# Decay exponents of a state-space layer: four heads by one matmul on 67 rows and one exp

**Profile.** How to read it: one execution, slowest core, us unless ns; L and a number is a source line. 1 busy time by engine, 2 the same in 40 slices (tenths; PEclk the granted TensorE clock), 3 DMA queues, 4 the chain that set the end, 5 groups by cost and what they waited for, 6 DMA issues and landing times.

```text
span 1912.2 us, 50327 instructions; the slowest of 8 cores (1902.6 to 1912.2 us)
## 1 busy us (share of the span) xinstructions
PE 1657.0 (87%) x14704; PEld 1111.3 (58%) x14704; DVE 1298.0 (68%) x2483; ACT 1306.5 (68%) x3550; POOL 512.7 (27%) x646
## 2 busy tenths in 40 slices
PE   0799999899999999999999977788888888888886
PEld 0677777766667666666666643444444444444442
DVE  2366564346666666666666664788888888888885
ACT  5577766457776766777776665667777777777774
POOL 1011110111111111111111121344545454454542
PEclk9899999999999999999999978899999999999998
DMA  8679983237877767776765679756656665566653
GB/s 229 201 207 256 269 204 96 81 75 164 161 162 160 161 149 160 162 166 154 168 141 124 134 169 212 223 157 165 157 141 154 170 164 147 142 160 171 161 138 89
DMA packets 470728, 310.94 MB, mean 163 GB/s; under 512 B 405440, under 2 KB 405696, under 8 KB 469824
## 3 DMA queue, kind: packets, MB, share of 16 engines
q1 hardware_dynamic: 470464, 307.72, 65.9%
HBM read 137.77 MB, written 71.30 MB: 109 GB/s over the span
## 4 chain that ended last, share of the span: by engine, by line
PE 62%; DVE 12%; issue 11%; ACT 10%; DMA 3%; DVEq 1%; SPq 1%; ACTq 0%; POOL 0%; POOLq 0%
PE BK L464 18%; PE BK L507 9%; PE BK L1377 8%; PE BK L1395 8%; PE QP L596 4%; PE QP L603 3%; PE QP L1435 3%; ACT QP L1499 2%; PE BK L492 2%; DVE XXc L1567 2%; PE BK L625 2%; DVE Lt L1583 1%; ACT catbf L1524 1%; DMA stg<-w_in 1%; ACT xbcT L761 1%
## 5 line engine op out<-in xcount | busy, mean ns | idle before, releaser
L464 PE MATMUL BK<-hT,w_sb 128*128 128x256 bf16 x4128 | 497.8, 275 | 24.4 <-DVE tsm L916 12.2
L464 PEld LDWEIGHTS BK<-hT,w_sb 128*128 128x128 bf16 x4128 | 389.4, 98 | 103.7 <-issue 53.8
L776 ACT ACTIVATE P<-QP,nm 128x384 bf16<-128x384 f32 (+1 forms) x512 | 290.6, 574 | 139.4 <-DVE nm L1007 138.8
L1007 DVE TENSOR_REDUCE nm<-QP 128x2 f32<-128x770 f32 (+1 forms) x256 | 243.1, 950 | 182.4 <-PE QP L603 166.3
L1499 ACT ACTIVATE QP<-QP,BI 128x128 f32<-128x128 f32 x1024 | 290.8, 385 | 3.4 <-DMA os<-ob 2.3
L507 PE MATMUL BK<-xpad,dconv 128*128 128x256 bf16 x1760 | 223.6, 284 | 40.7 <-ACT xbcT L761 35.1
L1395 PE MATMUL BK<-wo,catT 128*128 128x512 bf16 x1024 | 244.6, 383 | 5.3 <-DMA catT<-catbf 5.3
L1377 PE MATMUL BK<-wzg,hTc 128*128 128x512 bf16 x1024 | 246.7, 385 | 0.0
L1583 DVE SCALAR_TENSOR_TENSOR Lt<-QP,CBm 128x512 bf16<-128x512 f32 x256 | 176.1, 688 | 90.1 <-ACT QP L1499 88.2
L507 PEld LDWEIGHTS BK<-xpad,dconv 128*128 128x128 bf16 x1760 | 170.7, 101 | 89.1 <-issue 59.0
L761 ACT ACTIVATE xbcT<-BK,cf 128x256 bf16<-128x256 f32 x352 | 145.6, 470 | 79.9 <-PE BK L507 79.9
(11 more groups left out here) (148 smaller groups left out, 2799.8 us busy)
## 6 DMA issues: line engine op xcount, KB each, us to landing
xf<-x SPq DMA_DIRECT2D x64, 512.0 KB, 5.3
os<-ob SPq DMA_DIRECT2D x32, 512.0 KB, 3.6
oc<-os SPq DMA_DIRECT2D x32, 512.0 KB, 6.0
xr<-x SPq DMA_DIRECT2D x32, 512.0 KB, 4.7
out<-fin SPq DMA_DIRECT2D x32, 512.0 KB, 3.3
stg<-w_in SPq DMA_DIRECT2D x24, 512.0 KB, 6.0
xbcs<-xbcT SPq DMA_DIRECT2D x32, 384.0 KB, 3.1
xbc<-xbcs SPq DMA_DIRECT2D x32, 384.0 KB, 4.4
```

Source lines behind the costliest of these rows:

```text
L464: m = pe.matmul(out[:, c * 256:(c + 1) * 256].rearrange("p (a b) -> p a b", a=2), w_sb[:, kc, col + c * 128:col + (c + 1) * 128], hT[t % 3 ...
L776: ac.activation(P4[g % 3][:, (q % 2) * 2 + par, c0:384], QK[2 * (q % 2) + par][:, c0:384], AF.Exp, bias=nm[m % 2][:, h:h + 1], accum_out=d ...
L1007: dv.tensor_reduce(nm[m % 2][:].rearrange("p (a b) -> p a b", a=2)[:, :, j], QP[:, b:b + 2, c0:385], axis=mybir.AxisListType.X, op=ALU.max ...
```

**Old kernel.**

| what | before |
|---|---|
| median of 3 runs (lowest to highest) | 1917.48 us (1916.67 to 1919.35) |
| the profiled execution, its span | 1913.23 us, 1912.2 us |
| busy: PE, VectorE, ScalarE, GpSimd | 87%, 68%, 68%, 27% |
| chain that ended last: PE, VectorE, issue, ScalarE, DMA | 62%, 12%, 11%, 10%, 3% |
| busy from 1300 to 1500 us: PE, VectorE, ScalarE, of 200 us | 175.79, 171.25, 146.98 us |
| load of biasQ (1544 KB), issue to landing | 10.8 us |

**Task.**

```python
a = (dt * A)                                   # 16 heads, two directions
cs = jnp.cumsum(a, axis=-1)                    # within a chunk of 128
tril = jnp.tril(jnp.ones((CHUNK, CHUNK), dtype=bool))
L = jnp.exp(jnp.where(tril, cs[..., :, None] - cs[..., None, :], -jnp.inf))
CB = jnp.einsum('bclgn,bcsgn->bgcls', Cc, Bc)
scores = CB[:, :, None] * L
y_diag = jnp.einsum('bghcls,bcsghp->bclghp', scores, X)   # X = xh * dt
```

**Modification.** The exponent cs(l) - cs(s) + ln(dt(s)) plus the mask of each group of four heads is now one matmul with a contraction over 67 rows. The stationary operand Wc (67 x 128) holds three rows of ones, three bf16 parts of ln(dt) - cs for 16 heads, and 16 rows that tell a position's block of eight. The moving operand Rr (67 x 512 for four heads) holds three parts of cs of these heads, a selector, and the mask by blocks. The exp then is one instruction over 512 columns without a bias. The parts are made on VectorE with positions on partitions (Wp), turned by one DMA transpose for two tiles, stored in HBM, and loaded by tile with three transfers. The matmuls of the transposed sums, the spread operand AX that GpSimd made for them, C3 and BI are gone.

```diff
-    sel_d = nc.dram_tensor("sel", [128, 32 * 128], BF16, kind="ExternalInput").ap()
+    sel_d = nc.dram_tensor("sel", [64, 32 * 128], BF16, kind="ExternalInput").ap()
...
+    cs_d = nc.dram_tensor("css", [NTH, 128, 2, 128], BF16, kind="Internal").ap()
...
-    BI = sb("BI", [128, NF, 64], F32)
-    C3 = sb("C3", [128, NTH, 128], BF16)
+
+
+    Rr = [None, sb("Rr1", [128, 2, 16, T], BF16)]
+    Wc = [sb("Wc%d" % i, [128, 2, T], BF16) for i in range(2)]
...
-    AX = at("AX", [128, 2, 2, 2, 4, 32], BF16)
-    R3 = at("R3", [128, 256], F32)
+    Wp = at("Wp", [128, 4, 128], BF16)
+    Wt = at("Wt", [128, 4, 128], BF16)
+    R3 = at("R3", [128, 2, 4, 16], F32)
...
-    sel = at("sel_sb", [128, 32, 128], BF16)
+    Rr[0] = at("Rr0", [128, 2, 16, T], BF16)
...
+        sp.dma_start(out=Rr[1][3:67].rearrange("p d h s -> p (d h s)"), in_=sel_d).then_inc(s_sel, 16)
         sp.dma_start(out=biasQ[:].rearrange("p a b -> p (a b)"), in_=bq_d).then_inc(s_bq, 16)
...
             for s in range(16):
                 q = pair(t, s)
+                J = t - 1 - NF
+                if 0 <= J < NF and s == 1:
+                    sp.wait_ge(s_wp, 4 * (J + 1))
+                    sp.wait_ge(s_cst, 16 * J)
+                    sp.dma_start_transpose(out=Wt[:], in_=flat(Wp[:])).then_inc(s_wT, 16)
+                if 0 <= J < NF and s == 8:
+                    i0 = tile_of(t - 1, 0)
+                    sp.wait_ge(s_wT, 16 * (J + 1))
+                    sp.dma_start(out=cs_d[i0:i0 + 2].rearrange("u p d s -> p u d s"),
+                                 in_=Wt[:].rearrange("p (u d) s -> p u d s", u=2)).then_inc(s_cst, 16)
...
-        if own(t):
-            pe.wait_ge(s_ax, 8 * (t - NF + 1))
-            for u in range(2):
-                pe.matmul(SM[:, 128 + u * 128:256 + u * 128], ident, cb[:, B_MSK:B_MSK + 128], start=False, stop=True,
-                          skip_group_check=True)
-                for d in range(2):
-                    for part in range(2):
-                        m = pe.matmul(SM[:, 128 + u * 128:256 + u * 128], flat(AX[:, part, u, d]), (trf, trb)[d],
-                                      start=False, stop=True, skip_group_check=True)
-            m.then_inc(s_csT, 1)
...
-            ac.activation(EXp(t), cst[:, 0:128], AF.Exp).then_inc(s_ex, 1)
+            ac.activation(EXp(t), cst[:, 64:192], AF.Exp).then_inc(s_ex, 1)
...
     def dv_cs(t):
         dv.wait_ge(s_cs, t + 1)
-        if own(t):
-            dv.wait_ge(s_csT, t - NF + 1)
         dv.wait_ge(s_ex, t)
         dv.wait_ge(s_cex, t)
-        dv.tensor_copy(cst[:, 0:128], SM[:, 0:128]).then_inc(s_cc, 1)
+        if own(t):
+            dv.wait_ge(s_wp, 4 * (t - NF))
+        dv.tensor_copy(cst[:, 64:192], SM[:, 0:128]).then_inc(s_cc, 1)
         dv.wait_ge(s_cc, t + 1)
-        dv.tensor_tensor(cst[:, 128:192], SM[:, 64:128], cst[:, 0:64], ALU.subtract).then_inc(s_dd, 1)
+        dv.tensor_tensor(cst[:, 192:256], SM[:, 64:128], cst[:, 64:128], ALU.subtract).then_inc(s_dd, 1)
...
+    def wpart(p):
+
+        return Wp[:].rearrange("p b (k c) -> p k b c", k=2)[:, :, :, 3 + 16 * p:19 + 16 * p]
 
     def dv_dec(t):
         dv.wait_ge(s_cex, t + 1)
         dv.tensor_tensor(DTDp(t), dtv[:], cex[:], ALU.mult).then_inc(s_dtd, 1)
         if own(t):
             J = t - NF
-            i0 = tile_of(t, 0)
             dv.wait_ge(s_ln, J + 1)
-            dv.tensor_tensor(BI[:, J, :], dtc[:], cst[:, 0:64], ALU.subtract).then_inc(s_bi, 1)
-            c3 = C3[:, i0:i0 + 2, :]
-            csT = SM[:, 128:384].rearrange("p (a b) -> p a b", a=2)
-            r3 = R3[:].rearrange("p (a b) -> p a b", a=2)
-            dv.wait_ge(s_csT, J + 1)
-            dv.tensor_copy(c3, csT).then_inc(s_c1, 1)
-            dv.wait_ge(s_c1, J + 1)
-            dv.tensor_tensor(r3[64:128], csT[64:128], c3[64:128], ALU.subtract).then_inc(s_c2, 1)
-            dv.wait_ge(s_c2, J + 1)
-            dv.tensor_copy(c3[64:128], r3[64:128]).then_inc(s_c3a, 1)
-            dv.wait_ge(s_c3a, J + 1)
-            dv.tensor_tensor(c3[96:128], r3[96:128], c3[96:128], ALU.subtract).then_inc(s_c3, 1)
+            dv.tensor_tensor(cst[:, 0:64], dtc[:], cst[:, 64:128], ALU.subtract).then_inc(s_bi, 1)
+            both = cst[:, 0:128].rearrange("p (k b h) -> p k b h", k=2, b=4)
+            dv.wait_ge(s_bi, J + 1)
+            dv.wait_ge(s_wT, 16 * J)
+            if J == 0:
+                dv.wait_ge(s_wp0, 1)
+            dv.tensor_copy(wpart(0), both).then_inc(s_wp, 1)
+            dv.wait_ge(s_wp, 4 * J + 1)
+            dv.tensor_tensor(R3[:], both, wpart(0), ALU.subtract).then_inc(s_wp, 1)
+            dv.wait_ge(s_wp, 4 * J + 2)
+            dv.tensor_copy(wpart(1), R3[:]).then_inc(s_wp, 1)
+            dv.wait_ge(s_wp, 4 * J + 3)
+            dv.tensor_tensor(wpart(2), R3[:], wpart(1), ALU.subtract).then_inc(s_wp, 1)
...
-    def po_ax(t):
-        po.wait_ge(s_alo, t + 1)
-        if t == NF:
-            po.wait_ge(s_axz, 1)
-        po.wait_ge(s_csT, t - NF)
-        for part, av in ((0, ahi), (1, alo)):
-            for d in range(2):
-                a3 = av[:].rearrange("p (u d h) -> p u d h", u=2, d=2)[:, :, d, :]
-                po.tensor_copy(AX[:, part, :, d, 0, d * 16:d * 16 + 16], a3).then_inc(s_ax, 1)
-                po.tensor_copy(AX[:, part, :, d, 2:4, d * 16:d * 16 + 16],
-                               a3.unsqueeze(2).to_broadcast([128, 2, 2, 16])).then_inc(s_ax, 1)
...
-        po.memset(AX[:].rearrange("p a b c d e -> p (a b c d e)"), 0.0).then_inc(s_axz, 1)
+        po.wait_ge(s_cb, 16)
+        po.tensor_copy(Wp[:], cb[:, B_MSK:B_MSK + 128].unsqueeze(1).to_broadcast([128, 4, 128])).then_inc(s_wp0, 1)
...
-                if s == 12 and t < NS and own(t):
-                    po_ax(t)
...
+        sp_cs(i)
         sp.dma_start(out=flat(xbc[b][:]), in_=xbc_d[i]).then_inc(s_lx[b], 16)
         sp.dma_start(out=Sb[b][:], in_=S_d[i]).then_inc(s_ls[b], 16)
...
+    def sp_cs(i):
+        b = i % 2
+        if i >= 2:
+            sp.wait_ge(s_lm, 8 * (i - 1))
+        sp.dma_start(out=Wc[b][0:67], in_=cs_d[i, 0:67]).then_inc(s_lc[b], 16)
+        for d in range(2):
+            sp.dma_start(out=Rr[b][0:3, d],
+                         in_=cs_d[i, 67:115, d].rearrange("(p h) s -> p h s", p=3)).then_inc(s_lc[b], 16)
...
-            pe.wait_ge(s_sel, 64)
+            pe.wait_ge(s_sel, 80)
+        if n == 0:
+            pe.wait_ge(s_lc[i % 2], 48 * (i // 2 + 1))
         pe.wait_ge(s_Lt, max(0, k - 1))
-        for j in range(4):
-            m = pe.matmul(LL[k % 2][:, j * 128:(j + 1) * 128], sel[:, d * 16 + hb * 4 + j, :], C3[:, i, :],
-                          start=j == 0, stop=True, skip_group_check=True)
-        m.then_inc(s_lm, 1)
+        pe.matmul(LL[k % 2][:], Wc[i % 2][0:67, d, :], Rr[i % 2][0:67, d, 4 * hb:4 * hb + 4, :], start=True, stop=True,
+                  skip_group_check=True).then_inc(s_lm, 1)
...
     def ac_L(i, n):
-        g, d, hb = group(n)
         k = 8 * i + n
         ac.wait_ge(s_lm, k + 1)
-        for j in range(4):
-            a = ac.activation(LL[k % 2][:, j * 128:(j + 1) * 128], LL[k % 2][:, j * 128:(j + 1) * 128], AF.Exp,
-                              bias=BIc(i, d, hb * 4 + j))
-        a.then_inc(s_Le, 1)
+        ac.activation(LL[k % 2][:], LL[k % 2][:], AF.Exp).then_inc(s_Le, 1)
...
-    blk = np.arange(16)
-    c[32:48, B_MSK:B_MSK + 128] = np.where(idx[None, :] // 8 < blk[:, None], MASK, 0.0)
-    c[48:64, B_MSK:B_MSK + 128] = np.where(idx[None, :] // 8 > blk[:, None], MASK, 0.0)
+    c[:, B_MSK:B_MSK + 3] = 1.0
+    c[idx, B_MSK + 51 + idx // 8] = 1.0
...
-    s = np.zeros((128, 32, 128), np.float32)
-    for k in range(32):
-        for p in (0, 64, 96):
-            s[p + k, k, :] = 1.0
-        s[32 + 16 * (k // 16) + idx // 8, k, idx] = 1.0
-    return s.reshape(128, -1).astype(ml_dtypes.bfloat16)
+    s = np.zeros((64, 2, 16, 128), np.float32)
+    for h in range(16):
+        s[[h, 16 + h, 32 + h], :, h] = 1.0
+    for k in range(16):
+        s[48 + k, 0] = np.where(idx // 8 < k, MASK, 0.0)
+        s[48 + k, 1] = np.where(idx // 8 > k, MASK, 0.0)
+    return s.reshape(64, -1).astype(ml_dtypes.bfloat16)
```

More of the change, by code:

```diff
@@ L109, in _build @@
     dtc = at("dtc", [128, 64], F32)
-    cst = at("cst", [128, 224], F32)
+    cst = at("cst", [128, 288], F32)
     cex = at("cex", [128, 64], F32)
@@ L185, in _build @@
     s_ws = [sem("ws%d" % b) for b in range(4)]
-    s_dca, s_dcd, s_ab0, s_ab, s_xz, s_sz, s_axz = (sem("dconv_act"), sem("dconv_dve"), sem("aexp"), sem("abc"),
-                                                    sem("xpad_zero"), sem("S_zero"), sem("AX_zero"))
+    s_dca, s_dcd, s_ab0, s_ab, s_xz, s_sz, s_wp0 = (sem("dconv_act"), sem("dconv_dve"), sem("aexp"), sem("abc"),
+                                                    sem("xpad_zero"), sem("S_zero"), sem("W_const"))
     s_x = [sem("x%d" % u) for u in range(2)]
@@ L195, in _build @@
     s_halo, s_xst = sem("halo"), sem("xbc_store")
```

(32 more changed lines are left out.)

**Outcome.** The edit saved 0.58% of the run time.

The changed kernel took 1905.42 us (median of 5, 1904.47 to 1912.17), the kernel before 1917.79 us beside it: a ratio of 0.9942, 95% interval 0.9924 to 0.9959. It is 12.4 us faster, where 35 us were forecast. The profiled execution's slowest core has a span of 1905.2 us.

A forecast was written before the change was run, and what follows sets the result against it. In the forward half TensorE was taken to stop only at tile boundaries, for VectorE's Lt behind ScalarE's exp. Sum: 1917 - 35 (tiles) - 6 (backward half) + 3 (start) + 3 (queue) = 1882 us, range 1858 to 1906.

The forecast's parts named there:

- 35 us from the tiles: Forward half, tile boundary: exp ends 0.45 us sooner, VectorE's earlier work starts up to 0.67 us sooner; 1.1 us a tile.
- TensorE gains nothing in the stream: Forward half, within a tile: the four matmuls removed take 0.22 us together, the one of 512 columns also 0.22 us.
- ScalarE is freed: Forward half: four exps busy 1.1 us become one of about 0.67 us; 256 groups, some 115 us of ScalarE, partly on the path.
- Backward half and start, 6 us less and 3 us more: Backward half loses transposed-sum matmuls and mask in 16 steps, 6 us; loading 512 KB ahead of biasQ costs 3 us at start.
- The strongest way to the slower side: Forward half: later catT stalls TensorE beyond the boundary's gain, 0.4 us net over 32 tiles, 1930 us; slower given 0.07.

**Why the forecast of 35 us was nearly three times too high.**

**The main cause.** The change made the kernel 12.4 us faster (1917.79 to 1905.42 us) because ScalarE's exps lost the bias operand, which the matmul took over. With the three new loads issued a tile earlier and four exps without a bias the kernel took 1897.7 us, 0.9905 of the kernel before beside it; with nothing added but a bias of zeros on these four exps, 1920.4 us, 1.0030 of the kernel before, and the period of a tile was 21.61 us, as in the kernel before (21.63 us). Much of what ScalarE gave was then caught by two other limits of the same tile: the three new loads at the head of the one transfer queue, and XXc, VectorE's product for the update of the running state, which ran into a multiply on GpSimd.

**35 us from the tiles: the step that failed.** The forecast took 1.1 us from each tile, as if the rest of the boundary stood still, and gave back 3 us in all for the new loads. Measured were 0.46 us a tile (21.63 to 21.17), 14.3 us in all, with the loads' price in it. What ScalarE's shorter time set free was not looked at:

- *XXc.* The forecast kept it at its duration before. VectorE came to it earlier, while GpSimd was still multiplying the state Sst, and its median went from 1.448 to 1.968 us, 0.52 us more in most tiles, at the very boundary where TensorE waits. Moved out of that overlap it took 1.22 us. With the bias put back it went to 1.45 us by itself: the collision came with VectorE's earlier start.
- *The queue.* The forecast had the mechanism (three more issues ahead of the load xbc, a later transpose of catT, the output projection's input) but priced each issue at 0.4 us. A load of Rr takes 0.74 us in the median and often more. From 1100 to 1880 us TensorE's wait for catT rose from at most 1 us to 16 to 30 us a core. After some of these waits the matmuls also ran at a lower clock: on the slowest core eight of them took 2.5 us or more instead of 1.9 after five of 21 waits, with a granted clock of 0.50 to 0.73 there.

These two do not add up one by one. With the loads moved a tile earlier alone the kernel took 1897.93 and 1903.14 us: the wait for catT fell to 0.5 us on the slowest core, the wait for Lt rose from 44.5 to 69.2 us. With GpSimd's multiply alone moved behind a later step of GpSimd's program, so that it no longer met XXc, it took 1899.39 us, and the wait for catT stayed at 29.9 us. Only both together brought 17 us: 1888.2 us and a period of 20.66 us, 0.97 us a tile or 30 us less than before. That comes near the 1.1 us, but it does not show that the forecast's share for ScalarE was right: XXc at 1.22 us is 0.23 us shorter there than in the kernel before, and ScalarE waits 17.9 us for a product of GpSimd that it hardly waited for before (0.1 us). The price of the bias alone, with the collision at XXc left in, was 0.63 us a tile (21.61 against 20.98).

**TensorE gains nothing in the stream: right.** Four matmuls of 128 columns took 0.22 us, one of 512 columns on 67 rows takes 0.22 us in the chain that ended last.

**ScalarE is freed: right, and by more than forecast.** The forecast set four exps with a bias against one without, 115 us less, and did not ask which of the two differences counts. The exps' busy time fell by about 143 us (290.8 to 147.7). The bias made most of it: with one, 128 columns were busy 0.283 us each, without one 0.188. That is 0.095 us for the operand. The Trainium skill, "ScalarE: Activation LUTs", section "What ACT_TABLE_LOAD costs", gives about 93 ns for each [128,1] pointer operand of an ACTIVATE; the trace agrees in this busy time, while the mean duration of a single exp, which overlaps its neighbours, rose by more (255 to 385 ns). The number of instructions made the rest: 1024 exps of 128 columns without a bias were busy 192.3 us against 147.7 us for 256 of 512. They cost no time with the limit at XXc in place; without it, that was not measured.

**Backward half and start, 6 us less and 3 us more: half met, and met.** The forecast's 6 us do not follow from its own terms: twice 0.24 us in 16 steps is 7.7 us even without the mask. In the two profiled executions compared above, the first convolution matmul starts 4.9 us later with the change (77.6 to 82.5 us, mean of the cores), the attention ends 2.4 us later (1177.1 to 1179.5), and the first XXc comes 3.3 us later. A single pair tells little here, because the kernel before with only GpSimd's multiply in the forward half moved started that matmul at 80.1 us. Over two kernels with the old backward half and six with the new one, it starts 2.7 us later on the mean, and from there to the attention's end the new one needs 3.0 us less. No run took these parts alone. That the load ahead of biasQ causes the late start is argued, not shown; the load of biasQ itself took 12.1 instead of 10.3 us from issue to landing.

**The strongest way to the slower side** was a later catT that stalls TensorE in every tile, for 1930 us. The stall came, in two tiles of three on one core (20 waits between 1240 and 1860 us on core 0), but smaller than what the boundary gave.

**What to carry to other kernels.**

When an engine that paces a boundary gets faster, list what will start earlier and what it then meets: here a product on VectorE met GpSimd's multiply, and a queue with three small loads at its head met TensorE's next need. Two limits that lie close together hide each other: here either edit brought 5 to 6 us alone and 11 to 12 us once the other was in. Small loads that are known a tile ahead belong where the queue waits anyway. A test of one operand needs the rest held still, as the bias of zeros did; and an edit that seems to cost nothing may only be hidden by a limit elsewhere, which stays open for the four exps.

**What was not expected of the hardware.**

- A bias column on an exp of 128 columns costs 0.095 us of ScalarE each (0.283 against 0.188 us busy), as much as half of the rest of the instruction.
- A bf16 product on VectorE with both operands in SBUF took 1.22 us alone and up to 1.98 us beside a GpSimd multiply of 128x1024 that was under way. It ended 1.07 to 1.12 us after that multiply's end, whether it had started 0.09 or 0.90 us ahead of it, in all 56 such meetings on the slowest cores of the two kernels. The Trainium skill, "SBUF — State Buffer", section "Who interferes with whom", says that a VectorE instruction with two SBUF inputs contends with a GpSimd instruction that reads SBUF; the trace agrees.
- A load of 12 KB to 3 partitions (Rr) took SyncE 0.69 us at the least and 0.74 us in the median, longer than the 0.48 us for 384 KB to 128 partitions (xbc), and 8 to 11 us right behind the weight loads of the forward half.
